# Turned keys of the second mixer copied out of PSUM by ScalarE in place of VectorE

## What was changed

The copies of the turned keys of unit 1 of each layer (the first two heads of the HGRN2 mixer) are taken from VectorE's list and put into ScalarE's, at the same slots. Units 0 and 2 keep theirs on VectorE. Both engines count their steps through `takes`, so that the semaphore values fit, and the state products of unit 1 wait for ScalarE's copy.

```diff
+    def takes(part, s):
+
+        return s[1] in part and (s[1] != "kt" or part is PE_PART or (part is ACT_PART) == (s[0] % 3 == 1))
+
     PE_PART = {"ss", "vm", "qk", "nrm", "sc", "pt", "pv", "gz", "vt", "kt", "ds", "a", "o", "n"}
-    ACT_PART = {"ss", "vm", "qk", "nrm", "sc", "rc", "pt", "ot", "gz", "pre", "scan", "mul1", "mul2", "vt", "o"}
+    ACT_PART = {"ss", "vm", "qk", "nrm", "sc", "rc", "pt", "ot", "gz", "pre", "scan", "mul1", "mul2", "vt", "kt",
+                "o"}
...
-                c[e] += s[1] in have
+                c[e] += takes(have, s)
...
+                elif name == "kt":
+                    act.wait_ge(la_psum, N(unit, name, i, "pe"))
+                    if i == 0:
+                        st(A_(KLT[0:META, 0, :], L[0:META, 0:256], ACT.Copy))
+                        st(A_(KLT[0:CH, 1, :], L[0:CH, 256:512], ACT.Copy))
+                        A_(KLT[CH:P, 2, :], L[CH:P, 256:512], ACT.Copy).then_inc(la_act, 1)
+                    else:
+                        A_(KLT[0:CH, 3, :], L[0:CH, 0:256], ACT.Copy).then_inc(la_act, 1)
...
-                        if s[1] in ACT_PART:
+                        if takes(ACT_PART, s):
                             (mla if s[1] in MLA_NAMES else la)(*s)
...
-                        if s[1] in DVE_PART:
+                        if takes(DVE_PART, s):
                             (mla if s[1] in MLA_NAMES else la)(*s)
...
                 elif name == "ds":
-                    pe.wait_ge(la_dve, N(unit, "kt", 1, "dve"))
+                    if u == 1:
+                        pe.wait_ge(la_act, N(unit, "kt", 1, "act"))
+                        pe.wait_ge(la_dve, N(unit, "mul3", 0, "dve"))
+                    else:
+                        pe.wait_ge(la_dve, N(unit, "kt", 1, "dve"))
```

## What the kernel has to compute

```python
def chunk_gated_linear_attention(q, k, v, log_g):
    ...
    b = jnp.cumsum(log_g, axis=2)
    b_last = b[:, :, CHUNK - 1:CHUNK]
    ...
    d_state = jnp.einsum('bnjhd,bnjhv->bnhdv', k * jnp.exp(b_last - b), v)
    decay = jnp.exp(b_last[:, :, 0])

    def step(S, inp):
        ds_n, dec_n = inp
        return dec_n[..., None] * S + ds_n, S
    ...

def hgrn2_branch(x_q, x_f, x_i, x_g, lower_bound, o_norm):
    f = lower_bound + (1.0 - lower_bound) * jax.nn.sigmoid(x_f.astype(jnp.float32))
    log_f = jnp.log(f)
    k = 1.0 - f
    ...
```

## Baseline

| | us |
|---|---|
| median of 3 executions | 1870.81 |
| lowest, highest | 1867.78, 1871.62 |
| profiled execution, its time | 1866.54 |
| its span | 1864.8 |

### Its profile

The page is one execution under the profiler, slowest core; times in us unless marked ns, Lnnn a source line. Parts: engine busy times, 40 slices in busy tenths (PEclk is TensorE's granted clock), DMA queues, the critical chain, the costliest instruction groups (busy, mean ns, idle before and its releaser), DMA issues.

```text
span 1864.8 us, 29522 instructions
## 1 busy us (share of the span) xinstructions
PE 1805.5 (97%) x10738; PEld 1574.8 (84%) x10738; DVE 1480.8 (79%) x1741; ACT 1282.7 (69%) x1629; POOL 110.4 (6%) x94
## 2 busy tenths in 40 slices
PE   8998999999999998999999999999999999999998
PEld 7888888899998888889888888888888888888886
DVE  7868787555547788777788898888889889898897
ACT  6767766434345776875777877777777777777776
POOL 0000003000010000004300100000000010000101
PEclk9999999999998999999999999999999999999999
DMA  6323324455553333335899999999999999999995
GB/s 221 125 92 124 113 91 147 145 172 173 167 185 133 114 114 114 115 112 179 318 393 370 396 371 368 401 367 393 377 365 395 374 390 379 361 404 369 362 408 213
DMA packets 87108, 485.37 MB, mean 260 GB/s; under 512 B 11646, under 2 KB 11950, under 8 KB 43744
## 3 DMA queue, kind: packets, MB, share of 16 engines
q1 hardware_dynamic: 83936, 476.01, 67.9%
q0 software_dynamic: 2944, 8.09, 1.7%
q10 hardware_dynamic: 144, 0.13, 0.0%
HBM read 477.17 MB, written 8.41 MB: 260 GB/s over the span
## 4 chain that ended last, share of the span: by engine, by line
PE 79%; DVE 11%; ACT 7%; issue 3%; POOL 0%; DMA 0%; SPq 0%; ACTq 0%; POOLq 0%; DVEq 0%
PE bank L1741 11%; PE bank L1740 11%; PE bank L1745 11%; PE bank L1448 8%; PE bank L1450 7%; PE bank L1449 7%; PE bank L1758 5%; PE bank L1757 5%; PE bank L1763 5%; DVE lo L952 2%; ACT hi L662 2%; PE bank L1772 1%; PE bank L1617 1%; PE bank L1620 1%; PE bank L1597 1%
## 5 line engine op out<-in xcount | busy, mean ns | idle before, releaser
L1279 DVE TENSOR_TENSOR mlo<-mraw,mhi 128x2048 fp32r<-128x2048 f32 x282 | 641.4, 2290 | 95.6 <-ACT mhi L843 82.1
L843 ACT ACTIVATE mhi<-mraw 128x2048 fp32r<-128x2048 f32 x283 | 540.5, 1916 | 107.6 <-PE bank L1763 50.5
L1448 PE MATMUL bank<-UH,hi 128*128 128x272 f32 (+1 forms) x1376 | 415.3, 302 | 19.6 <-DVE UL L965 8.7
L1450 PE MATMUL bank<-UH,lo 128*128 128x272 f32 (+1 forms) x1376 | 398.1, 289 | 0.0
L1449 PE MATMUL bank<-UL,hi 128*128 128x272 f32 (+1 forms) x1376 | 396.7, 288 | 0.0
L662 ACT ACTIVATE hi<-raw 128x1024 fp32r<-128x1024 f32 (+1 forms) x220 | 229.5, 1044 | 121.7 <-PE bank L1450 120.2
L1740 PE MATMUL bank<-mhi,xh 128*128 128x512 f32 x768 | 303.7, 395 | 0.1
L952 DVE TENSOR_TENSOR lo<-raw,hi 128x1024 fp32r<-128x1024 f32 (+1 forms) x220 | 266.4, 1224 | 42.1 <-ACT hi L662 41.6
L1741 PE MATMUL bank<-mhi,xl 128*128 128x512 f32 x768 | 299.8, 390 | 0.0
L1448 PEld LDWEIGHTS bank<-UH,hi 128*128 128x128 f32 x1376 | 261.5, 190 | 33.3 <-issue 27.4
L1449 PEld LDWEIGHTS bank<-UL,hi 128*128 128x128 f32 x1376 | 262.6, 191 | 1.1 <-issue 0.5
(11 more groups left out here) (333 smaller groups left out, 2448.9 us busy)
## 6 DMA issues: line engine op xcount, KB each, us to landing
mraw<-in_w_exp SPq DMA_DIRECT2D x336, 1024.0 KB, 5.6
raw<-in_w_dense SPq DMA_DIRECT2D x212, 512.0 KB, 3.4
raw<-in_w_dense SPq DMA_DIRECT2D x8, 384.0 KB, 3.0
wuq<-in_w_uq SPq DMA_DIRECT2D x2, 1024.0 KB, 8.4
hT<-in_tokens SPq DMA_DIRECT2D x4, 272.0 KB, 3.8
wukv<-in_w_ukv SPq DMA_DIRECT2D x2, 512.0 KB, 8.8
u_rows<-utok SPq DMA_DIRECT2D x1, 1024.0 KB, 4.4
y_rows<-acc SPq DMA_DIRECT2D x1, 1024.0 KB, 4.0
```

Source lines behind the costliest of these rows:

```text
L843: A_(mhi[k % MHI][:], mraw[k % MRAW][:], ACT.Copy).then_inc(mhi_made, 1)
L1279: TT(mlo[k % MRAW][:], mraw[k % MRAW][:], mhi[k % MHI][:].bitcast(F32), ALU.subtract).then_inc(mlo_made, 1)
L1448: MM(ps, h, xh_, start=first, stop=False)
L1450: return MM(ps, l, xh_, start=False, stop=last)
```

## On the chip

The edit hardly moved the run time (-0.29%).

| | before | after |
|---|---|---|
| median of 6 executions, us | 1869.59 | 1862.76 |
| lowest, highest, us | 1867.0, 1871.62 | 1861.32, 1864.12 |
| profiled execution: time, span, us | 1866.54, 1864.8 | 1864.12, 1862.4 |
| its mean granted clock | 0.992 | 0.991 |

The ratio after to before is 0.9971, with a 95% interval of 0.9959 to 0.9982: faster by 0.29%, 6.8 us between the medians. The two profiled executions are only 2.4 us apart, since the profiled one of after (1864.12 us) is the slowest of its six and that of before (1866.54 us) faster than all six of its own. Each such number mixes two things, as the experiments show: work saved directly, and the share of TensorE's full clock that the execution was granted. (The stages were placed only roughly ahead of the prediction.

The account below looks back on a forecast made before the run. VectorE was taken to set the pace at one place per layer, with TensorE waiting for its gate product; 2 x 1.23 = 2.5 us less, 0.2 us given back, made 1868.5 us, range 1865.5 to 1871.5 us.

Parts of the forecast that it names:

- the outcome held most likely: Whole kernel: time within 0.2% of before, chance 0.66; faster by over 0.2% had 0.27, slower by over 0.2% had 0.07.
- the same sum: Once per layer, 2 x 1.23 = 2.5 us less, with 0.2 us taken off for later waits for ScalarE.
- three copies of 1.23 us together stood on VectorE ahead of the gate product for which TensorE waited: Each layer, VectorE: three key copies from 180.93 to 182.16 us delay the gate product that frees TensorE's PSUM bank.
- TensorE would get all of it in each layer: At the gate product: 1.23 us is less than TensorE's waits of 1.7 and 2.1 us, so all is gained.
- the fourth copy, which stands behind the gate products, does not matter: On VectorE in each layer: the fourth copy stands behind the gate products and is not on the path TensorE waits for.
- ScalarE has room: ScalarE ahead of its split of 180.91 us: an idle stretch of 1.86 us fits the three copies.
- its later split has no reader near: ScalarE's split behind the fourth copy: some 0.5 us of delay, with no reader near.
- The 0.2 us that the forecast took off for later waits: Later waits for ScalarE were to give back 0.2 us of the 2.5 us gain.
- nothing else moves: Dense channel mixer and experts behind the change: run as before, their start moving by the same amount.

## Looking back

### Why the prediction was wrong in size

- The forecast was 1868.5 us, 2.5 us of gain less 0.2 us, most likely within 0.2%. Measured were 1862.76 us, 0.29% faster. The direction of the sum was right; the outcome held most likely and the range (1865.5 to 1871.5 us) were not.
- The measured gain has two causes: the copies no longer stand ahead of the gate product for which TensorE waits (some 2.5 us), and the work behind runs at a higher granted clock (some 3 us).
- About half of the distance from 1868.5 to 1862.76 us is the starting point: the forecast took 2.3 us off 1870.81 us, the median of three executions, and 71 executions of the kernel before have a median of 1867.97 us. From there the same sum gives 1865.7 us, and the other 2.9 us are gain that the sum lacks: mostly the clock's part, told below.
- That three copies of 1.23 us together stood on VectorE ahead of the gate product for which TensorE waited, and that TensorE would get all of it in each layer: right. The waits fell from 1.7 and 2.1 us to 0.5 and 0.8 us, the changed kernel gains 1.25 and 1.23 us on the kernel before at these two places of the traces, and at equal granted clock the executions are 2.4 us apart. With all copies left on VectorE but the gate products put first, VectorE and ScalarE were as busy as before and the kernel took 1863.29 us beside 1868.28 us.
- That the fourth copy, which stands behind the gate products, does not matter: right. With it alone moved to ScalarE the kernel took 1867.95 us beside 1868.28 us, and both waits stayed.
- That ScalarE has room, and that its later split has no reader near: right; the split started 0.4 us later and nobody waited. The 0.2 us that the forecast took off for later waits were not given back: the lead at the end is 2.46 us.
- The step that failed is "nothing else moves": the stages behind were taken to run as before, only sooner. They run at a higher granted clock. Over 16 executions of the changed kernel the mean clock is 0.9936, over 71 of the kernel before 0.9908. In a line through all kernels' executions 0.001 more clock goes with 1.07 us less, so that is worth 3.0 us (2.0 to 3.6 us by the slopes of either kernel alone), beside the direct saving of 2.4 us. The median spans of these executions are 5.6 us apart, of which the two steps in the traces explain 2.5 us, so the clock's part is put at 3 us by this way too. The 6.8 us between the first medians rest on six executions of each alone.
- Where the clock comes from: mostly the second layer's saving. With the gate products put first there alone the mean clock was 0.9932 and the kernel took 1864.32 us beside 1867.74 us; with it in the first layer alone the clock was 0.9915, hardly above the 0.9911 of the kernel before beside it, and it took 1865.53 us. Filling 0.9 and 1.0 us of TensorE's waits for the gate product with idle products, with the later work left where it was, gave 0.9901. So less idle time at the place of the change is not the cause. In the trace of the kernel before, TensorE's waits of 1.6 us near 800 us and 1.8 us near 838 us are each followed by a stretch at the lower level, 1.2 GHz; in the traces with the order changed in both layers, or in the second alone, the same waits are there and the clock stays at 2.4 GHz. Between the traces of the kernel before and of the order changed in both layers that pair of stretches is worth 1.8 us.
- The Trainium skill, page "TensorE: Matmul & The Clock Gate", Part 1, states that the chip's watch over the engine's activity runs freely and does not start anew with the kernel, so what one kernel is granted varies from run to run. The traces agree: of two executions of the changed kernel, with the same waits, one was granted 0.73 from 800 to 804 us and the other 1.00. If the moment at which the watch meets the kernel were left to chance alone, a shift would be expected to change nothing on average; the means of 0.9908 and 0.9936 show that something does here.
- What stays open: why a lead of 1.2 us in the second layer makes the lower level rarer. Of eleven traces, the six without a saving there have the lower level behind at least one of the two waits; of the five with it, four have it behind neither and one, the first of the changed kernel, behind both. A lag of 1.3 us in the second layer, made with sixteen idle products, left the mean at 0.9912. A kernel has one trace or two, so where the other executions had their stretches was not seen. Of the 3.0 us at most the 1.8 us of the pair are located. An estimate from the traces is less: without a saving in the second layer ten of the twelve waits are followed by the lower level, with it two of ten, and 1.8 us times the difference is about 1.2 us. Moving only the first three copies to ScalarE, which saves as much directly, reached a mean clock of 0.9922; it is 0.0014 below that of the whole change, with a standard error of 0.0007, so it may be chance.

### What to carry to other kernels

An engine with idle time can still stand in the way: look for the wait of the bottleneck that a short piece of work of the helper ends, and at what the helper does just ahead of that piece that could be done behind it. Reordering on the same engine was worth as much as giving the work to another. Where the bottleneck is TensorE and its clock is not always whole, a saving can be more or less than its sum, since what is granted of the clock behind later waits changes with it; so two traces alone don't tell what a change is worth. Ten executions or more of each kernel tell the whole gain, and comparing them at equal clock tells which part of it was saved directly.

### What was not expected of the hardware

- TensorE's granted clock fell to the lower level behind waits as short as 1.6 us, with work on both sides of them: 0.65 granted from 800 to 804 us. Behind the same waits in a trace with the work up to there 1.2 us nearer to the last long wait it did not.
- What a stretch at the lower level costs hangs on whether TensorE sets the pace there: 0.25 us near 802 us, where TensorE at full clock waits 0.65 us for VectorE at 805 us, and 1.57 us near 840 us, where it is busy throughout.
- Sixteen idle products of one 128 x 128 constant took 3.74 us, less than the 4.3 us worked out ahead from 0.27 us each; four of them ahead of the other wait had taken 1.06 us.
